# Expert stage of a hybrid encoder rebuilt: inner groups of 512 in a pipeline across experts, one gather of all routed pairs, token sums kept in PSUM

## The diff under test

The token rows are split into hi and rest straight from `x_res`; the pre-norm's channel gain is applied when the gathered columns are evicted, and its per-token factor `rstd` moves behind the matmuls: it and the gate reach each expert's slots by a small matmul (`slot_scales`) and are applied as the scale of the silu and of the evicted output. One gather writes all 512 routed pairs, sorted by expert, into `packed`; each expert then copies its 128 columns out of it at a start read from a register. Groups have 512 inner columns: two units of w1 into bank 0, two of w3 into bank 1, two of w2 of the group before into banks 2 and 3. The stream of groups crosses the border of experts. The results of all experts are added up by the matmul in PSUM banks 4 to 7, with no `acc` and no DVE adds. The number of units, their bytes and their matmuls stay as they were. Core of the diff (ACT, DVE and PE parts):

```diff
-GE = FE // GW
+GX = FE // CW
-EXPERT_UNITS = 3 * GE
+GROUP_UNITS = 6
+EXPERT_UNITS = GROUP_UNITS * GX
...
# ACT
+            def pick(h, at):
+                nc.scalar.activation(hT_hi[:, 4 * h:4 * h + 4, 0:P], packed[:, 4 * h:4 * h + 4, bass.ds(at, P)], ACT.Copy)\
+                    .then_inc(pick_h, 1)
+            def silu_group(q, last_up):
+                act.wait_ge(unit_used, last_up + 1)
+                nc.scalar.activation(silu_x, bank[0][:, :], ACT.Silu, scale=grs[:, 1:2]).then_inc(siluX_ok, 1)
+            def turned(q):
+                act.wait_ge(gTx_ps, q + 1)
+                nc.scalar.activation(gTx_hi, bank[1][:, :].rearrange("p (f s) -> p f s", f=4), ACT.Copy).then_inc(gTx_h, 1)
...
+                for j in range(GX):
+                    own = not last or j < GX - 1
+                    for x in range(GROUP_UNITS * j, GROUP_UNITS * j + (GROUP_UNITS if own else 0)):
+                        if not last or x + 2 < EXPERT_UNITS - LEAD:
+                            hi(at(x + 2), v + x + 2, i * (EXPERT_UNITS // RAW))
+                        if x % GROUP_UNITS == 1:
+                            if j == GX - 1:
+                                act.wait_ge(grs_ok, n + 2)
+                            silu_group(q + (j + 1), at(GROUP_UNITS * j + 1))
+                        if j == 1 and x % GROUP_UNITS == 3:
+                            act.wait_ge(ST_ps, n + 1)
+                            nc.scalar.activation(ST[:, :], bank[0][:, 0:SEQ], ACT.Copy).then_inc(ST_ok, 1)
+                        if j == GX - 2 and x % GROUP_UNITS == 3 and not last:
+                            scales(n + 1, bank[0][:, SEQ:SEQ + 2])
+                            start_at = act.value_load(starts[0:1, r, bass.ds(i + (e0 + 1), 1)], min_val=0, max_val=SLOTS)
+                            act.wait_ge(unit_used, at(GROUP_UNITS * j + 4))
+                            for h in range(2):
+                                pick(h, start_at)
+                        if x % GROUP_UNITS == 5:
+                            if j == GX - 1:
+                                act.wait_ge(gs_ok, n + 1)
+                                act.wait_ge(unit_used, at(EXPERT_UNITS))
+                                for h in range(2):
+                                    out_of(h)
+                            turned(q + (j + 1))
...
# DVE
+            def gated_hid(q, last_up):
+                dve.wait_ge(unit_used, last_up + 1)
+                dve.wait_ge(siluX_ok, q + 1)
+                nc.vector.tensor_tensor(hid_x, bank[1][:, :], silu_x, ALU.mult).then_inc(hidX_ok, 1)
-                for q in range(4):
-                    dve.wait_ge(back_ps, n * 4 + (q + 1))
-                    nc.vector.scalar_tensor_tensor(quarter(acc, q), bank[q][:, :], gate[:, q % 2, bass.ds(e, 1)],
-                                                   quarter(acc, q), ALU.mult, ALU.add).then_inc(acc_ok, 1)
...
+                link(nc.vector.tensor_reduce(place[:, :, :], both, AX, ALU.add))
+                for t in range(NT):
+                    link(nc.vector.tensor_scalar(S_all[:, t, :], iota_all, place[:, 0, t:t + 1], None, ALU.is_equal))
+                    nc.vector.scalar_tensor_tensor(S_all[:, t, :], iota_all, place[:, 1, t:t + 1],
+                                                   S_all[:, t, :].bitcast(F32), ALU.is_equal, ALU.add).then_inc(S_all_ok, 1)
...
# PE
-            def gather(m):
-                pe.wait_ge(S_ok, (m + 1) * NT)
-                for b in range(2):
-                    for i in range(4):
-                        k = 4 * b + i
-                        cols = slice(k * P, (k + 1) * P)
-                        dst = bank[6 + b][:, i * P:(i + 1) * P]
-                        for t in range(NT):
-                            nc.tensor.matmul(dst, xg_hi[:, t, cols], S[:, t, :], start=t == 0, stop=False)
-                            last = nc.tensor.matmul(dst, xg_lo[:, t, cols], S[:, t, :], start=False, stop=t == NT - 1)
-                    last.then_inc(pick_ps, 1)
+            def gather():
+                def part(k, t):
+                    cols = slice(k * P, (k + 1) * P)
+                    dst = bank[k % 4][:, :]
+                    nc.tensor.matmul(dst, xg_hi[:, t, cols], S_all[:, t, :], start=t == 0, stop=False)
+                    last = nc.tensor.matmul(dst, xg_lo[:, t, cols], S_all[:, t, :], start=False, stop=t == NT - 1)
...
+                for j in range(GX):
+                    x = GROUP_UNITS * j
+                    more_up = not last or j < GX - 1
+                    if more_up:
+                        pe.wait_ge(siluX_ok, q + (j + 1))
+                        if j == 2:
+                            pe.wait_ge(ST_ok, n + 1)
+                        for k in range(2):
+                            if j == GX - 1:
+                                if k == 0:
+                                    pe.wait_ge(grs_ok, n + 2)
+                                pe.wait_ge(pick_l, (n + 1) * 2 + (k + 1))
+                            up(at(x + k), v + x + k, k, bank[0][:, :])
+                        if j == 0 and e0:
+                            give_back(n - 1, False)
+                        pe.wait_ge(gTx_l, q + (j + 1))
+                        for k in range(2):
+                            up(at(x + 2 + k), v + x + 2 + k, k, bank[1][:, :])
+                        if j == 1:
+                            pe.wait_ge(siluX_ok, q + (j + 2))
+                            pe.wait_ge(S_ok, (n + 1) * NT)
+                            turn_S()
+                        if j == GX - 2 and not last:
+                            pe.wait_ge(siluX_ok, q + (j + 2))
+                            slot_scales(n + 1, i + (e0 + 1), bank[0][:, SEQ:SEQ + 2])
+                        x += LEAD
+                    else:
+                        pe.wait_ge(gTx_l, q + (j + 1))
+                    for k in range(2):
+                        down(at(x + k), v + x + k, k, j == 0 and k == 0, j == GX - 1 and k == 1,
+                             last and j == GX - 1 and k == 1)
+                    if more_up:
+                        turn_group(q + (j + 1))
+                if last:
+                    give_back(n, True)
```

More of the change, by code:

```diff
@@ L120, in build @@
         pos2 = sb("pos2", [P, NT, NE], F32)
+        gch = sb("gch", [P, KD], F32)
+        counts = sb("counts", [P, 3, NE], F32)
+        start = sb("start", [P, NE], F32)
+        slot = sb("slot", [P, NT, NE], F32)
+        first = sb("first", [P, 2, NT, NE], F32)
+        place = sb("place", [P, 2, NT], F32)
+        starts = sb("starts", [P, 2, NE], I32)
+        gr = sb("gr", [P, NT, NE, 2], F32)
+        grs = sb("grs", [P, 2], F32)
+        gs = sb("gs", [P, 1], F32)
         rt = sb("rt", [P, 8, NT], F32)
@@ L456, in step @@
+                        nc.scalar.activation(gT_hi[:, 1 - par, :, :],
+                                             bank[2 + 1 - par][:, :].rearrange("p (f s) -> p f s", f=2),
                                              ACT.Copy).then_inc(gT_h, 1)
[L457 to L461, removed]
@@ L508, in moe_round @@
-            def moe_round(r):
[L509 to L513, removed]
+                    hi(DENSE_AT + (s + 3), DENSE_AT + sl + 3, turns)
+                    if like == 0:
+                        act.wait_ge(rstd_ok, 2)
+                    act.wait_ge(unit_used, DENSE_AT + (s + 2))
+                    for t in range(NT):
+                        nc.scalar.activation(silu[:, par, t, :], bank[up_bank(like, t)][:, 0:GW], ACT.Silu,
+                                             scale=rstd[:, 0, t:t + 1]).then_inc(silu_ok, 1)
@@ new lines, in step, with pack @@
+                    if like >= 2:
+                        hi(DENSE_AT + (s + 4), DENSE_AT + sl + 4, turns)
+                over_groups(act, GD, 3, step)
+                par = (GD - 1) % 2
+                act.wait_ge(gT_ps, GD)
+                nc.scalar.activation(gT_hi[:, par, :, :], bank[2 + par][:, :].rearrange("p (f s) -> p f s", f=2),
+                                     ACT.Copy).then_inc(gT_h, 1)
+            def pack():
+                for k in range(0, KD, 2):
+                    act.wait_ge(packed_ps, k + 1)
+                    nc.scalar.activation(packed[:, k, 0:SLOTS], bank[k % 4][:, :], ACT.Copy, scale=gch[:, k:k + 1])\
+                        .then_inc(packed_a, 1)
+                    if k % 4 == 2:
+                        act.wait_ge(packed_a, k // 2 + 1)
+                        act.wait_ge(packed_d, k // 2 + 1)
+                        pick(k // 4, 0)
@@ new lines, in scales, with lead_in @@
+            def scales(n, source):
+                act.wait_ge(gr_ps, n + 1)
+                nc.scalar.activation(grs[:, :], source, ACT.Copy).then_inc(grs_ok, 1)
+            def lead_in(r):
+                u = MOE_AT + r * ROUND_UNITS
+                n = r * NE
+                if r:
+                    act.wait_ge(unit_used, u)
```

(188 more changed lines are left out.)

410 lines of the change are left out of this document (204 added, 206 removed).

## What the kernel has to compute

```python
def moe_swiglu(h, router_w, router_b, w1, w3, w2):    # w1, w3: [8, 1024, 3584], w2: [8, 3584, 1024]
    logits = jnp.einsum('td,de->te', t, router_w) + router_b
    top_vals, top_idx = lax.top_k(logits, TOP_K)        # 2 of 8
    top_w = jax.nn.softmax(top_vals, axis=-1)
    gate = jnp.sum(jax.nn.one_hot(top_idx, N_EXPERTS) * top_w[..., None], axis=1)
    out = jnp.zeros_like(t)
    for e in range(N_EXPERTS):
        out = out + gate[:, e:e + 1] * swiglu(t, w1[e], w3[e], w2[e])   # (silu(t w1) * (t w3)) w2
```

## Where the time went without the edit

| what | value |
|---|---|
| measured, median of 3 | 1552.25 us (1550.29 to 1554.26) |
| span of the profiled execution | 1551.0 us |
| PE busy | 1505.7 us, 97% |
| PE weight loads | 1234.9 us, 80% |
| DVE busy | 1210.8 us, 78% |
| ACT busy | 975.0 us, 63% |
| DMA moved | 442.40 MB, mean 285 GB/s |
| PE's share of the chain that ended last | 89% |

### Profiler output for the unedited kernel

The page is one execution under the profiler, slowest core; times in us unless marked ns, Lnnn a source line. Parts: engine busy times, 40 slices in busy tenths (PEclk is TensorE's granted clock), DMA queues, the critical chain, the costliest instruction groups (busy, mean ns, idle before and its releaser), DMA issues.

```text
span 1551.0 us, 20474 instructions
## 1 busy us (share of the span) xinstructions
PE 1505.7 (97%) x6994; PEld 1234.9 (80%) x6994; DVE 1210.8 (78%) x1064; ACT 975.0 (63%) x868; POOL 28.5 (2%) x34
## 2 busy tenths in 40 slices
PE   8999999999999899999999999999999999999996
PEld 7788888888788788788878878878877887887885
DVE  5557655566577798888879888979888888988987
ACT  5344544445344677677767767767767777776774
POOL 1000000000001100000000000000000000000001
PEclk9999999999999999999999999999999999999999
DMA  9545555544444399789979979979988997997992
GB/s 375 196 172 173 177 185 184 194 179 169 165 179 160 120 374 375 298 353 377 362 275 373 375 281 375 371 291 362 374 347 308 374 374 280 371 375 291 373 377 98
DMA packets 62354, 442.40 MB, mean 285 GB/s; under 512 B 7008, under 2 KB 7008, under 8 KB 9456
## 3 DMA queue, kind: packets, MB, share of 16 engines
q1 hardware_dynamic: 60624, 436.14, 73.7%
q0 software_dynamic: 1696, 5.81, 1.1%
HBM read 440.87 MB, written 1.05 MB: 285 GB/s over the span
## 4 chain that ended last, share of the span: by engine, by line
PE 89%; DVE 3%; issue 3%; ACT 3%; DMA 1%; DVEq 0%; ACTq 0%; SPq 0%
PE bank L977 28%; PE bank L979 27%; PE bank L978 27%; PE bank L1161 2%; ACT w_hi L368 2%; DVE w_lo L588 1%; PE bank L1057 1%; PE bank L998 1%; PE bank L1007 1%; DMA x_res<-x 1%; ACT L470 1%; DVE gates L863 0%; DVE hT_lo L838 0%; PE bank L985 0%; PE bank L1067 0%
## 5 line engine op out<-in xcount | busy, mean ns | idle before, releaser
L588 DVE TENSOR_TENSOR w_lo<-raw,w_hi 128x2048 fp32r<-128x2048 f32 x413 | 945.7, 2291 | 259.8 <-ACT w_hi L368 251.0
L368 ACT ACTIVATE w_hi<-raw 128x2048 fp32r<-128x2048 f32 x413 | 789.7, 1914 | 176.8 <-PE bank L979 172.2
L977 PE MATMUL bank<-w_hi,hT_hi 128*128 128x512 f32 x1360 | 545.1, 401 | 15.3 <-DVE gates L863 12.1
L979 PE MATMUL bank<-w_hi,hT_lo 128*128 128x512 f32 x1360 | 531.8, 391 | 0.0
L978 PE MATMUL bank<-w_lo,hT_hi 128*128 128x512 f32 x1360 | 530.9, 390 | 0.0
L977 PEld LDWEIGHTS bank<-w_hi,hT_hi 128*128 128x128 f32 x1360 | 255.9, 188 | 70.7 <-issue 13.6
L979 PEld LDWEIGHTS bank<-w_hi,hT_lo 128*128 128x128 f32 x1360 | 255.8, 188 | 54.8
L978 PEld LDWEIGHTS bank<-w_lo,hT_hi 128*128 128x128 f32 x1360 | 256.5, 189 | 49.7 <-issue 0.5
L977 PE MATMUL bank<-w_hi,gT_hi 128*128 128x512 f32 x536 | 209.9, 392 | 0.0
L979 PE MATMUL bank<-w_hi,gT_lo 128*128 128x512 f32 x536 | 208.8, 389 | 0.0
L978 PE MATMUL bank<-w_lo,gT_hi 128*128 128x512 f32 x536 | 208.6, 389 | 0.0
(11 more groups left out here) (151 smaller groups left out, 719.5 us busy)
## 6 DMA issues: line engine op xcount, KB each, us to landing
raw<-units_b SPq DMA_DIRECT2D x336, 1024.0 KB, 4.8
raw<-units_a SPq DMA_DIRECT2D x77, 1024.0 KB, 4.8
gain_pre<-gains POOLq DMA_DIRECT2D x4, 512.0 KB, 4.0
gain_post<-gains POOLq DMA_DIRECT2D x4, 512.0 KB, 4.4
x_res<-x SPq DMA_DIRECT2D x2, 512.0 KB, 9.3
gain_pre<-ln_gb POOLq DMA_DIRECT2D x2, 512.0 KB, 6.6
out<-x_res SPq DMA_DIRECT2D x4, 256.0 KB, 2.1
cst<-consts SPq DMA_DIRECT2D x1, 640.0 KB, 21.4
```

The source lines that it names most:

```text
L368: nc.scalar.activation(w_hi[:, like % SPLIT, :], raw[:, like % RAW, :], ACT.Copy).then_inc(hi_ready, 1)
L588: nc.vector.tensor_tensor(w_lo[:, like % SPLIT, :], raw[:, like % RAW, :], w_hi[:, like % SPLIT, :].bitcast(F32), ALU.subtract).then_inc(l ...
L977: nc.tensor.matmul(dst, xh, wh, start=start, stop=False)
L979: return nc.tensor.matmul(dst, xl, wh, start=False, stop=stop)
```

## Timing with the edit

The kernel now needs 2.4% less time.

The changed kernel took 1515.25 us (median, 1513.38 to 1518.24) beside 1551.4 us of the kernel before (four executions of each): a ratio of 0.9761, 95% interval 0.9747 to 0.9776, so 2.4% faster, 36.2 us. The forecast was 1520 us with a range of 1501 to 1536.

What follows compares the result with a forecast made beforehand. PE was taken to set the pace in the expert part, with only the borders to win: 45 us of savings less 16 of costs, 29 us net and some more if slack holds; likeliest 1520 us, range 1501 to 1536.

Steps and rivals of the forecast that it cites:

- Only the borders can be won: Expert part: PE is never idle inside an expert and its matmuls and bytes stay, so gain comes only between experts.
- The sum of what goes: Borders between experts: waits, seven of eight gathers, restart and drain of the group pipeline, together about 45 us saved.
- Seven of eight gathers: Borders: eight gathers occupy about 29 us, the one replacing them about 7 us; 22 us net saved.
- The waits, 18 us: Two PE waits at each border, 12.1 + 6.1 = 18 us in all, go; the DVE adds are counted in them.
- Restart and drain: Group pipeline at the borders between experts: no longer restarting and draining saves perhaps 5 us more.
- slot scales: Added work that brings the scales to each expert's slots: estimated to cost 2 us.
- The chain before the first expert: Longer serial place sums, one-hots and packed-column evictions: 6 us cost, net of POOL adds and scalings that leave.
- Work that leaks into the stream: ACT and DVE work from the old drain overruns about 1 us of slack per unit: 1 us an expert, 8 us.
- strongest way to the other side: Each of 56 groups of 512 stalls PE 0.8 us before a weight split: 45 us, 1568 us; slower given 0.05.
- the hope that the slack would hold: Stream of groups: some gain beyond the net 29 us if ACT's and DVE's slack holds; no size given.

## Looking back

### Why the prediction was right, and where its steps were off

**Main cause.** The kernel is faster because TensorE no longer stops, nor does extra work, between two experts. The period from expert to expert fell from 127.8 to 120.7 us, seven times 7.15 = 50 us, and about 13 us came back ahead of the first expert (4.9) and at the two ends of the expert part (7.7). Of the 7.15 us, the old trace shows 3.5 as gather matmuls, 1.7 as the wait for the adds and 0.9 as the wait ahead of the return (the matmuls that bring an expert's output back to token order); the other 1.0 was not told apart. Putting back into the new kernel what had held TensorE between experts (32 gather matmuls, the return ahead of the next expert, and a wait for four VectorE adds) brought the period to 126.0 us, 37 of the 50 us, and the time to 1551.03 us against 1551.88 of the kernel before, ratio 0.9994 (0.9983 to 1.0005). That the two times agree so closely is in part chance: the 13 us of the borders that were not put back are as many as the new kernel loses elsewhere.

**Only the borders can be won: right.** Inside an expert both kernels run 4.6 TensorE instructions a microsecond at 374 and 375 GB/s. The larger groups of 512 bring nothing there; their part, if any, is to make the border easy to cross.

**The sum of what goes, about 45 us: near, but not as a sum of parts.** The 45 have the one new gather taken off already. Without that, the forecast had about 48 us at seven borders (25 of gathers, 18 of waits, 5 of restart and drain), and 50 were measured. The new gather costs 3.7 us more than the first old one (7.4 against 3.7), near the forecast's 3.4. The parts were taken as independent, and they are not:

- *Seven of eight gathers, 22 us net of the new one.* This step failed as it was put. The gather did hold TensorE for 3.6 us an expert, but at the old border it hid the drain of ScalarE and VectorE: two weight splits, the picked columns and the output eviction. With the gather thinned to 2 matmuls in the kernel before, the return began 8.98 us after the last transposes, just as before; the wait ahead of the return took the gather's place, 29.5 us instead of 6.1, the granted clock fell to 0.50 behind it, and the kernel took 1567.14 us against 1552.3. In the new kernel the same two costs overlap the other way round: the return at the border alone costs 16.8 us, 1532.01, and gather and return together 22.7, 1537.94. So in the old kernel nothing was to be won by the gather alone; what it alone would cost in the new kernel was not run.
- *The waits, 18 us, with the adds counted in them.* Right in kind. The next expert waited for all four adds, since their banks were its working banks. With gather and return put back, four VectorE adds that must all end before the next expert starts cost 13.1 us more (1537.94 to 1551.03); with a wait for the first add alone they cost nothing that can be told (1538.36). The same amount of VectorE work, spread inside the experts, cost nothing that can be told: 1517.47 against 1515.25, with the period at 120.7 us in both.
- *Restart and drain, 5 us.* Not measured apart: some 7 us are left of the 50 when the gather matmuls and the two waits are taken off, and the slot scales, which were forecast to cost 2 us, are not told apart from them.

**The chain before the first expert, 6 us: too high.** From the last boundary to the first expert matmul it is 35.5 us instead of 30.6, so 4.9, but 3.7 of these are the wide gather, which the forecast counted elsewhere. The chain ahead of the gather grew by 1.2 us, from 26.9 (492.13 to 519.06) to 28.1 (490.13 to 518.26).

**Work that leaks into the stream, 8 us: wrong.** VectorE's and ScalarE's lumps of work (picks, evictions, one-hots) were forecast to overrun a slack of about 1 us in each expert. TensorE's waits for split weights in the stream are 1.4 us in all, and 23.1 us of VectorE work added to it left them at 1.4. The forecast's strongest way to the other side, 0.8 us in each of 56 groups, did not occur for the same reason.

**What it did not see: the two ends, about 8 us.** The pipeline now starts and drains once, and there it loses time that the old one did not. In the lead-in TensorE waits 3.7 us, because VectorE splits the sixth unit before it makes the first product, and the granted clock falls to 0.65 behind that; at the end it waits 1.8 us for the last turned group. With the product moved ahead of that split the wait was 1.5 us, the clock stayed at 1.00 and the stretch was 3.8 us shorter, but the kernel's time, 1513.33 us against 1515.25, cannot be told from the changed kernel's. This missed cost is about as large as the leak that was forecast and did not come. That the total of 1520 us was only 5 us off is therefore luck in part. The forecast's own sum, 29 us less than the 1552.25 us known then, gives 1523 us; the 3 us from there to 1520 had no term, only the hope that the slack would hold.

### What to carry to other kernels

Price a border between two pipeline runs as one thing, by the time from the last operation of one run to the first of the next, and ask what sets it: work that an engine does there may lie in the shadow of another engine's drain, and taking it out alone can even cost time. The same work inside a steady stream with slack is free; moving it there is what pays. When a counter starts at a value other than zero, work out which event a wait is for before rebuilding it.

### What the runs showed of the hardware

Taking work from TensorE made the kernel slower. With seven of the eight gathers thinned to 2 matmuls in the kernel before, the engine was empty for 4.2 us at each border. At three borders it came back at a granted clock of 0.50, 1.2 GHz, and at four it fell to that about 1 us later; 512-column matmuls then started 0.43 us apart for 6.8 to 9.1 us. The mean clock of the run was 0.978 against 0.994. The kernel before, with waits of 0.9 and 1.8 us and work between them, kept 1.00 at six of seven borders, and fell to 0.59 in one window at the other, the second. The Trainium skill, "TensorE: Matmul & The Clock Gate", section "What's actually happening", says that the throttled state is the default and activity releases it; the trace agrees: 0.50 behind the empty 4.2 us, 1.00 again with matmuls running. Its section "Wait — 56ns, not 53.3ns?" has 426.7 ns between 512-column matmuls at 1.2 GHz, which the 0.43 us here agrees with, and 215.7 ns at 2.4 GHz, where this kernel shows 0.227 us in its stream; the measurement decides.

The old gather's matmuls of 128 columns started 0.11 us apart, half of the 0.227 us of 512 columns and not a quarter: one wide gather of 32 matmuls, 7.4 us (518.26 to 525.63), holds TensorE as long as two narrow ones, 3.7 us each (519.06 to 522.77), and not as long as four.
